# A Strassen feed-forward block on eight cores: where the first down matmul waits for the last gated product

## The edit

In `ffn` of `pe_prog`, the wait ahead of a down unit with q = 0 is taken out, and the matmuls of each down group are written out in place of the call of `mms`, so that a wait can stand between two of them. In the first group (l = 0) of a q = 0 unit, for A and for B, two waits are put in: one ahead of K chunk 0, for `(s, A, f1 - 4)`, the last product of the pair before the last; and one ahead of K chunk nk - 2, for `(s, A, f1 - 2)`, the last product of the last pair. All else is as before: the same matmuls with the same operands, in the same order. `b = bank(use)` now stands ahead of both waits, where it stood behind the one.

```diff
-                    if q == 0:
-                        e.wait_ge(g_ok, at(g_ok, (s, A, f1 - 2)))
                     for l in range(2):
                         dc = 2 * q + l
                         use = (s, "down", i, x, dc)
                         b = bank(use)
-                        mms(ps[:, b, lo:], lambda k: wt[:, k, l * 128:(l + 1) * 128], lambda k: gbuf[:, k, x, lo:],
-                            nk).then_inc(mm_ok, ev(mm_ok, use, [("w", t)]))
+                        for k in range(nk):
+                            if q == 0 and l == 0 and k == 0:
+                                e.wait_ge(g_ok, at(g_ok, (s, A, f1 - 4)))
+                            if q == 0 and l == 0 and k == nk - 2:
+                                e.wait_ge(g_ok, at(g_ok, (s, A, f1 - 2)))
+                            ins = e.matmul(ps[:, b, lo:], wt[:, k, l * 128:(l + 1) * 128], gbuf[:, k, x, lo:],
+                                           start=(k == 0), stop=(k == nk - 1), skip_group_check=True)
+                        ins.then_inc(mm_ok, ev(mm_ok, use, [("w", t)]))
```

## What the kernel has to compute

```python
def swiglu(x, w_gate, w_up, w_down):
    return (jax.nn.silu(x @ w_gate) * (x @ w_up)) @ w_down

h = h + 0.5 * swiglu(rmsnorm(h, ffn1_norm[i]), ffn1_w_gate[i], ffn1_w_up[i], ffn1_w_down[i])
...   # gated mixer of two branches (spatial gating, causal convolution), then
h = h + m @ w_out[i]
h = h + 0.5 * swiglu(rmsnorm(h, ffn2_norm[i]), ffn2_w_gate[i], ffn2_w_up[i], ffn2_w_down[i])
...   # a gated per-layer embedding and a last RMSNorm
```

## Baseline

| | |
|---|---|
| median of 3 runs | 3021.1 us (3018.7 to 3039.99) |
| the profiled execution's own time | 3019.74 us |
| its span, slowest core (core 1) | 3018.2 us |
| spans of the eight cores | 3013.6 to 3018.2 us |
| mean granted clock of the cores | 0.992 to 0.996 |
| PE busy | 2944.5 us, 98% |
| DVE busy | 1664.9 us, 55% |
| ACT busy | 459.7 us, 15% |
| POOL busy | 362.2 us, 12% |
| DMA | 421.29 MB, mean 140 GB/s |

### One profiled run, no edit

One profiled execution on the slowest core, in us unless ns is written; L12 is line 12 of the kernel. 1 busy time (PEld: TensorE's weight loads), 2 busy tenths in 40 slices (PEclk: granted clock), 3 DMA queues, 4 the chain that ended last, 5 costly groups with the idle time before them and its releaser, 6 DMA issues.

```text
span 3018.2 us, 47930 instructions; the slowest of 8 cores (3013.6 to 3018.2 us)
## 1 busy us (share of the span) xinstructions
PE 2944.5 (98%) x18009; PEld 1401.5 (46%) x18009; DVE 1664.9 (55%) x2551; ACT 459.7 (15%) x781; POOL 362.2 (12%) x453
## 2 busy tenths in 40 slices
PE   5999999999999999999999999999999999999997
PEld 2544555455544544444444444444444444444445
DVE  2474256525646977742788752256632663265467
ACT  2110011100112121030012030121100110011233
POOL 0000000000022031110032110220000000000430
PEclk9999999999999999999999999999999999999999
DMA  8654864476477677888769889866558645855733
GB/s 193 129 95 92 212 144 85 84 200 142 81 213 163 119 135 145 149 148 152 139 117 164 151 165 195 187 140 128 92 117 222 127 84 120 203 111 122 147 61 112
DMA packets 81121, 421.29 MB, mean 140 GB/s; under 512 B 10368, under 2 KB 14720, under 8 KB 41856
## 3 DMA queue, kind: packets, MB, share of 16 engines
q0 software_dynamic: 40880, 291.26, 55.7%
q1 hardware_dynamic: 40016, 126.97, 12.2%
HBM read 650.72 MB, written 58.72 MB: 235 GB/s over the span
## 4 chain that ended last, share of the span: by engine, by line
PE 93%; DVE 3%; DMA 2%; issue 1%; ACT 0%; SPq 0%; POOL 0%; DVEq 0%; POOLq 0%; ACTq 0%
PE ps L507 54%; PE ps L577 30%; PE ps L700 7%; DMA low<-xT 1%; PE ps L669 1%; DMA ring<-f1g 1%; DVE low L1120 0%; DVE h L1120 0%; DVE h L1602 0%; PE ps L748 0%; DVE rs L1607 0%; PE ps L513 0%; DVE h L1362 0%; DVE rs L1115 0%; ACT sq L861 0%
## 5 line engine op out<-in xcount | busy, mean ns | idle before, releaser
L507 PE MATMUL ps<-low,ring 128*128 128x512 bf16 (+2 forms) x5440 | 1053.8, 354 | 5.8 <-DVE low L1293 5.7
L507 PEld LDWEIGHTS ps<-low,ring 128*128 128x128 bf16 x5440 | 481.3, 98 | 549.5 <-issue 17.5
L507 PE MATMUL ps<-h,ring 128*128 128x512 bf16 (+2 forms) x2432 | 509.6, 370 | 21.2 <-DVE h L1120 9.2
L507 PEld LDWEIGHTS ps<-h,ring 128*128 128x128 bf16 x2432 | 238.9, 98 | 284.8 <-issue 32.6
L1444 DVE SCALAR_TENSOR_TENSOR h<-low,dww_sb,h 128x512 f32<-128x512 bf16 x480 | 361.9, 819 | 0.0
L577 PE MATMUL ps<-low,ring 128*128 128x512 bf16 x1280 | 279.5, 379 | 0.9 <-DVE h L1362 0.9
L577 PE MATMUL ps<-h,ring 128*128 128x496 bf16 x1216 | 260.1, 372 | 0.0
L577 PEld LDWEIGHTS ps<-low,ring 128*128 128x128 bf16 x1280 | 125.2, 98 | 152.2 <-issue 1.4
L1362 DVE SCALAR_TENSOR_TENSOR low<-ps,low 128x496 f32<-128x496 f32 (+1 forms) x96 | 65.1, 679 | 218.3 <-PE ps L507 218.3
L1362 DVE SCALAR_TENSOR_TENSOR h<-ps,h 128x512 f32<-128x512 f32 (+1 forms) x96 | 65.6, 684 | 216.9 <-PE ps L507 216.6
L577 PEld LDWEIGHTS ps<-h,ring 128*128 128x128 bf16 x1216 | 117.7, 98 | 131.2
(11 more groups left out here) (172 smaller groups left out, 2653.9 us busy)
## 6 DMA issues: line engine op xcount, KB each, us to landing
ring<-win POOLq DMA_DIRECT2D x96, 1024.0 KB, 10.1
ring<-f1g POOLq DMA_DIRECT2D x22, 1024.0 KB, 10.8
ring<-f1u POOLq DMA_DIRECT2D x22, 1024.0 KB, 14.6
ring<-f2g POOLq DMA_DIRECT2D x22, 1024.0 KB, 10.4
ring<-f2u POOLq DMA_DIRECT2D x22, 1024.0 KB, 13.3
ring<-f1d POOLq DMA_DIRECT2D x16, 1024.0 KB, 12.0
hsp<-low SPq DMA_DIRECT2D x32, 512.0 KB, 11.9
h<-hsp SPq DMA_DIRECT2D x16, 1024.0 KB, 17.3
```

Source lines behind the costliest of these rows:

```text
L507: ins = e.matmul(out, lhs(k), rhs(k), start=(first and k == 0), stop=(k == nk - 1), skip_group_check=True)
```

## Measured

Change in run time: -0.46%.

| | before | changed |
|---|---|---|
| median | 3019.2 us (13 runs) | 3007.25 us (13 runs) |
| ratio of the times | | 0.9954, 95% interval 0.9941 to 0.9968 |
| span of the slowest core in the profile | 3018.2 us (core 1) | 3005.7 us (core 6) |
| spans of the eight cores | 3013.6 to 3018.2 us | 2998.5 to 3005.7 us |

The medians differ by 12.0 us, the spans by 12.5 us; the ratio says 13.9 us, between 9.7 and 17.8. The forecast was a gain of 10.9 us and a time of 3010.2. The mechanism is best read from the traces, where the stretches within one FFN repeat from core to core to 0.05 us.

The account below looks back on a forecast made before the run. TensorE, busy 98% of the span, was taken to bound the kernel; only its idle time could shrink. Gains of 6.06 us (f1) and 4.88 (f2), together 10.9, from 3021.1 gave 3010.2 us; 8-in-10 range 3004 to 3018.

Parts of the forecast that it names:

- The ceiling, start to start: Six FFN slice boundaries: lateness from possible to actual first down matmul, 2.04 to 2.11 us each, 12.43 us in all.
- The cover of 14 or 10 matmuls: First down units: 14 matmuls (2.9 or 3.0 us) hide the late product; 10 in slice 2 lose 0.1 us each.
- The bank: First down units: only f2's slice 0 (bank 5) waits for its bank, about 1.3 us, and gains only 0.79 us.
- The price of added waits: Down units: 12 more waits on PE, taken to cost 0; 2.4 us kept for the range.
- Arrival at the end: After each boundary PE sets the pace, so the whole 10.9 us reaches the kernel's end, past the norm hand-over.
- The sum: All six boundaries: 6.06 us in f1 and 4.88 in f2, together 10.9 us off PE's path.
- the fifth rival: Larger gain, from no bank wait in f2's slice 0 or an avoided clock fall: 3006 to 3009 us, chance 0.04.
- That waits cost: Down units: mid-unit waits cost 0.2 us each, 2.4 us, time 3012.6; chance 0.16 shared with loss at the hand-over.
- that the gain is eaten at the hand-over: Norm hand-over after f1 eats f1's 6.1 us, time 3016; chance 0.16 shared with waits costing time.
- that most slices wait for a bank: First units wait for their bank in most slices, gaining 4.7 us in all, time 3016; chance 0.05.
- The clock rival: A stop in first units brings half clock, 2.75 us more each, at all six: 3027 us; chance 0.03.
- a clock fall near the end may be missed: Part of the larger-gain case: the shift avoids a clock fall at a hand-over, 2.75 us more; case chance 0.04.

Follow-up runs that it names:

- chunk 8: Changed kernel with the wait for the last product ahead of K chunk 8 (4 in slices of 12) instead of the last two: 3010.0 us, ratio 0.9972.
- one write more: Changed kernel with the last product written once more, so its wait is met later: 3008.17 us, ratio 0.9967 to the kernel before.
- three more: Changed kernel with the last product written three times more, each waiting for the one before: 3017.3 us, ratio 0.9991 to the kernel before.

## Review

### Why the prediction was right

- *The ceiling, start to start.* The difference between an idle time as printed and one taken from start to start showed in the stretches: 2.08, 2.04, 2.07 us at the boundaries that were freed wholly, where 1.92, 1.88 and 1.91 had been printed. Adding up the printed waits would have missed 0.16 us at each.
- *The cover of 14 or 10 matmuls.* Right for the slices of 16. For those of 12 the term was mis-sized: I charged 0.1 us each for a weight load that can't run ahead, with 0.05 us to spare. They lost nothing (23 x 0.209 without a stop). What was off is the lateness: 1.93 us, not 2.08, since the 0.11 us of the bank wait behind the late one belonged to the old order and not to the product. The stops of the sweep (chunk 8, chunk 4, one write more, three more) fit 1.93 and 1.97 us to some 0.05 us, but for the one late add named above; what a fall of the clock adds comes on top.
- *The bank.* Counting the rotation through the program gave banks 4, 2, 0, 5, 1, 3, and the trace shows a bank wait at the fourth and nowhere else, of 1.15 us as printed, with a gain there of 0.77 us for a forecast of 0.79. Two kernels with moved rotation show it from both sides.
- *The price of added waits.* Taken as 0, measured as 0 over 2792 of them. The reading of the unit with 16 waits at half pace as a matter of the clock, not of the waits, holds.
- *Arrival at the end.* The hand-over comes 2.0 us sooner behind M7 on all cores. With the change in FFN 1 alone the stretches up to FFN 2 are 5.9 us shorter by the medians of the eight cores, for 6.1 forecast; that the slowest span fell by 6.4 is partly the start.
- *The sum.* 10.9 us forecast; by the stretches of the two slowest cores 11.4 at the boundaries and 1.1 at the start, ahead of the change, which is luck. Of the 0.5 us that the boundaries have over the forecast nearly all lies in the mixer's stretch: 0.1 is that of FFN 1's slice of 12, the rest is within that stretch's scatter. With the 2.02 us read at the hand-over in place of the mixer's 2.41, the boundaries give 11.0 us. The forecast time, 3010.2, was 3 us too high: 1.9 us of it because the three times it started from have a median of 3021.1 and all thirteen one of 3019.2.
- *The rivals.* The measured 3007.25 lies where the fifth rival, a larger gain, had put its time, and inside the forecast's 3006 to 3014 as well, so the time alone doesn't decide between them. The traces do: the wait for bank 5 was there, and the slowest core's clock fell near the end in both kernels. That waits cost, that the gain is eaten at the hand-over, and that most slices wait for a bank, fell by the runs above. The clock rival did not happen here, but its mechanism is real: an idle time made longer brings it on, and a stop of 2.02 us inside a first unit was enough on some cores. That a clock fall near the end may be missed is chance: it differed between cores of one execution.

What I overlooked: the wait of 0.94 us at the far end of FFN 2's slice 0, where M4 waits for bank 0. It stood in the waits of before and has the same cause as the bank wait that I did count.

### What to carry to other kernels

When a wait at a stage's border is on data that only the last part of an accumulation needs, move it to that part, and then ask what the old wait covered: the buffer's release is next. Count a rotating buffer's place through the program at both ends of the stage, for every modulus that the rotation has; here one place was worth 2.4 us. Measure what a wait costs from start to start, and put the wait that will be late last among those ahead of an instruction. A wait moved behind too little work leaves a stop in the middle, so count the cover against the lateness.

### What the runs showed of the hardware

- Idle time of PE can cost more than its length. Idle times of 1.9 us at the boundaries cost their length at all 48 places (granted clock 1.00 behind each). Behind 2.02 us the granted clock fell to 0.50 at 5 of 16, behind 2.7 us at 19 of 40, behind 4.2 us at all six boundaries of core 4, with up to 2.75 us more per 32 matmuls. The 1.9 us cost no more than their length as single idle times in a dense stream: at the hand-over only 1.1 us of matmuls stands between idle times of 1.75 and 2.10 us, and behind them the clock is at 0.50. The Trainium skill (TensorE: Matmul & The Clock Gate, "HAM oscillation — how this bites in real kernels") warns of waits that bring the clock down again and again. The traces agree for the waits made longer.
- A met wait between matmuls of a running stream cost nothing that 2792 of them could show (3006.81 against 3007.25 us); the same kind of wait behind one that is just being released cost 0.11 us.
- A stop in the middle of an accumulation in PSUM cost its own length, 1.34 us for 1.35, as long as the clock held.
